# Moving the issue of the first projection's weight chunks and of the small constants out of the opening block

**Profile.** The page is one execution under the profiler, slowest core; times in us unless marked ns, Lnnn a source line. Parts: engine busy times, 40 slices in busy tenths (PEclk is TensorE's granted clock), DMA queues, the critical chain, the costliest instruction groups (busy, mean ns, idle before and its releaser), DMA issues. The chain is left out here.

```text
span 2636.5 us, 31771 instructions
## 1 busy us (share of the span) xinstructions
PE 2026.7 (77%) x12959; PEld 1112.6 (42%) x12959; DVE 697.2 (26%) x1856; ACT 407.2 (15%) x751; POOL 81.8 (3%) x87
## 2 busy tenths in 40 slices
PE   2976997768699999999379967777777464658785
PEld 1854474547433333333365732322222343535553
DVE  0155026862201010101425430000000335441112
ACT  1123113521100000000205210000000213111110
POOL 0000000000000000000100000000000000001111
PEclk7988998989699999999788979999999686769998
DMA  8210239951399999999420139999999320229996
GB/s 287 64 33 17 80 134 385 357 210 64 135 379 366 392 381 397 381 402 389 170 87 1 49 151 421 420 421 420 420 419 409 114 80 1 80 103 412 399 405 260
DMA packets 178348, 665.44 MB, mean 252 GB/s; under 512 B 19948, under 2 KB 63761, under 8 KB 141332
## 3 DMA queue, kind: packets, MB, share of 16 engines
q1 hardware_dynamic: 163128, 625.49, 61.1%
q0 software_dynamic: 10944, 23.09, 2.4%
q10 hardware_dynamic: 4124, 14.72, 1.4%
HBM read 653.78 MB, written 26.23 MB: 258 GB/s over the span
## 5 line engine op out<-in xcount | busy, mean ns | idle before, releaser
L2080 PE MATMUL PS<-ring,AREA 128*64 128x512 f32 x1792 | 414.6, 604 | 127.4 <-DMA ring<-moe_w_down_in 40.2
L1821 PE MATMUL PS<-ring,AREA 128*32 128x512 f32 x4608 | 511.3, 599 | 0.7 <-DMA ring<-moe_w_up_in 0.7
L132 PE MATMUL PS<-ring,AREA 128*128 128x256 f32 (+2 forms) x1496 | 334.0, 386 | 10.0 <-PEq L88 10.0
L132 PEld LDWEIGHTS PS<-ring,AREA 128*128 128x128 f32 x1496 | 286.8, 193 | 55.9 <-issue 17.3
L2080 PEld LDWEIGHTS PS<-ring,AREA 128*64 128x64 f32 x1792 | 142.4, 138 | 362.9 <-issue 345.0
L1821 PEld LDWEIGHTS PS<-ring,AREA 128*32 128x32 f32 x4608 | 145.2, 111 | 329.3 <-issue 323.4
L530 PE MATMUL PS<-IDENT,AREA 128*128 128x128 f32 (+1 forms) x286 | 60.0, 400 | 187.7 <-PEq L88 187.7
L2093 PE MATMUL PS<-ring,AREA 128*64 128x256 f32 x1024 | 119.9, 388 | 22.7 <-DMA ring<-w_gate_in 14.0
L530 PEld LDWEIGHTS PS<-IDENT,AREA 128*128 128x128 f32 (+1 forms) x286 | 54.8, 214 | 193.0 <-issue 192.5
L132 PE MATMUL PS<-AREA 128*64 128x128 f32 (+5 forms) x616 | 126.2, 366 | 5.9 <-ACT AREA L768 3.1
L132 PE MATMUL PS<-AREA,ring 128*128 128x512 f32 (+1 forms) x336 | 118.5, 516 | 14.6 <-PEq L88 14.6
(11 more groups left out here) (336 smaller groups left out, 1632.5 us busy)
## 6 DMA issues: line engine op xcount, KB each, us to landing
ring<-moe_w_gate_in SPq DMA_DIRECT2D x128, 1024.0 KB, 8.6
ring<-moe_w_up_in SPq DMA_DIRECT2D x128, 1024.0 KB, 9.9
ring<-moe_w_down_in SPq DMA_DIRECT2D x128, 1024.0 KB, 8.7
ring<-ada_w_in SPq DMA_DIRECT2D x48, 1024.0 KB, 10.4
ring<-w_gate_in SPq DMA_DIRECT2D x32, 1024.0 KB, 9.8
ring<-w_up_in SPq DMA_DIRECT2D x32, 1024.0 KB, 10.3
ring<-w_down_in SPq DMA_DIRECT2D x32, 1024.0 KB, 10.2
ring<-w_ada_in SPq DMA_DIRECT2D x24, 1024.0 KB, 8.4
```

The costliest lines, as they stand in the source:

```text
L132: ins = pe.matmul(out, left, right, start=first and i == 0, stop=last and i == len(pairs) - 1, skip_group_check=True)
L1821: ins = pe.matmul(K.PS[32 * j:32 * j + 32, bank, :], left[:, k, b * P + 32 * j:b * P + 32 * j + 32], w[i // 2][:, i % 2, half * 512:half * ...
L2080: ins = pe.matmul(K.PS[i * C:i * C + C, first_bank + half, :], left[:, (2 * c + k) * P + i * C:(2 * c + k) * P + i * C + C], pair[i][:, k, ...
```

**Timings so far.**

| What | Value |
|---|---|
| Median of 3 runs | 2632.14 us (2626.57 to 2635.97) |
| Profiled execution, its own time | 2638.27 us |
| Profiled execution, its span | 2636.5 us |
| TensorE busy | 2026.7 us, 77% of the span |
| VectorE busy | 697.2 us, 26% |
| ScalarE busy | 407.2 us, 15% |
| DMA moved | 665.44 MB, mean 252 GB/s |

**Reference program.**

```python
w_ada, b_ada = ada_w[layer], ada_b[layer]
mod = (jax.nn.silu(c) @ w_ada + b_ada)[:, None, :]
mod_c = (jax.nn.silu(c_ctx) @ w_ada + b_ada)[None, None, :]
sh1, sc1, g1, sh2, sc2, g2 = jnp.split(mod, 6, axis=-1)
csh1, csc1, cg1, csh2, csc2, cg2 = jnp.split(mod_c, 6, axis=-1)
h = rms_norm(x, norm_mix_g[layer]) * (1.0 + sc1) + sh1
hc = rms_norm(xc, norm_mix_g[layer]) * (1.0 + csc1) + csh1
...
y, yc = even_layer_mixer(h, hc, even_w_in[j], ...)
```

**Change tried.** The opening's `feed` is told 2 instead of 8 chunks, so it issues chunks 6 and 7 and ends. The turn block behind it gets a sync part that issues two more chunks (8 and 9). The first projection's sync part issues four more (10 to 13), then all of `K.rest`, and then does its own `feed` of 6 as before.

```diff
@@ project
         @block.sync
         def _(sp):
+            if beside:
+                beside["sync"](sp)
             K.feed(sp, n_chunks)
@@ other_constants
+    def sync(sp):
+        K.feed(sp, 4)
+        for dst, src in K.rest:
+            sp.dma_start(dst, src).then_inc(K.rest_loaded, 16)
+
...
-    return {"at": 3, "tensor": tensor, "vector": vector, "scalar": scalar}
+    return {"at": 3, "sync": sync, "tensor": tensor, "vector": vector, "scalar": scalar}
@@ opening
         @block.sync
         def _(sp):
-            K.feed(sp, M.n)
-            for dst, src in K.rest:
-                sp.dma_start(dst, src).then_inc(K.rest_loaded, 16)
+            K.feed(sp, 2)
@@ turn
-def turn(K, tiles, n, source, drain, banks=8):
+def turn(K, tiles, n, source, drain, banks=8, feed=0):
...
+        @block.sync
+        def _(sp):
+            K.feed(sp, feed)
+
@@ modulated
-    turn(K, tiles, KT, lambda t, k: K.YN[:, t, k * P:k * P + P], drain)
+    turn(K, tiles, KT, lambda t, k: K.YN[:, t, k * P:k * P + P], drain, feed=2 if normed else 0)
```

**Outcome.** The kernel now needs 0.96% less time.

The changed kernel takes 2607.69 us, the median of 5 runs (2603.22 to 2608.81), against 2632.14 us before. The ratio is 0.9904, with a 95% interval from 0.9883 to 0.9925: about 25 us less, between 20 and 31. The profiled execution took 2605.28 us of its own, with a span of 2603.5 us.

The account below looks back on a forecast made before the run. The sync engine's list of issues was taken to bound the kernel at the opening's barrier. 2632.1 us less 26.4 for the idle time and 1 for an earlier last chunk gave 2604.7, predicted as 2605, 8 times in 10 between 2597 and 2613.

Parts of the forecast that it names:

- the sync engine's list of issues held the barrier: End of the opening: the barrier waits for the sync engine's issues; moving them behind it saves 26.4 us.
- the opening's last chunk would land 1 us earlier: Opening: without projection chunks sharing the DMA engines, its last chunk lands about 1 us earlier, between nothing and 2.4.
- chunks 8 and 9 and the constants would be there in time: First projection: chunk 8 arrives in time; constants end near 68 us, needed near 86; no moved chunk comes late.
- all behind it only shifts: Behind the moved loads: the same ring feeds everything six chunks ahead, so it only shifts, with no further gain or loss.
- The route to a slower kernel, a projection at 1.2 GHz: First projection: new pauses leave it at 1.2 GHz, 83 us more, about 2688 us; chance of any slower kernel 0.02.

Follow-up runs that it names:

- all six kernels: The kernel before (2635.35 us beside the variants), the changed kernel (2607.69 us in another set), and the four other variants.
- four other variants: Changed kernel with, in the opening again: constants alone (2609.74 us); chunks 8 to 13 alone (2612.94); constants, then those chunks (2624.01); or constants issued five times (2700.44).

**Why the prediction was right.**

The main cause of the gain is the barrier at the end of the opening. The sync engine went on issuing DMAs there until 61.7 us, 25.9 us after the last arithmetic, and every engine waited: VectorE's idle time ahead of the next block was 26.42 us before and 0.39 us after the change. The forecast was 2605 us (2597 to 2613) from 2632.1; 2607.7 were measured.

- That the sync engine's list of issues held the barrier: right. With the constants alone put back into the opening their issues ran from 18.5 to 40.2 us and the next block started at 40.7 us, 5.7 us later than in the changed kernel; with the six chunks alone put back it started at 41.6, 6.6 us later. In the kernel before the two lists stood one behind the other: 5.6 us of the chunks' behind the arithmetic, 20.3 us of the constants', and 0.5 us from the last issue to the next block. With one of the lists gone, the other costs only some 6 us, since most of it runs beside the opening's own work.
- What made the list so long was in part the data, which the forecast did not say. The last two chunks took 2.92 us each to issue, with no slot to wait for, where one took 0.37 with few under way. The constants took 20.3 us behind the chunks and 17.8 us alone; most of the difference lies in their first two issues, 1.11 and 1.77 us against 0.25 and 0.33. By these figures some 8 us of the 26.4 were the DMA engines' pace and some 18 the issues' own time, an estimate.
- That the opening's last chunk would land 1 us earlier once no chunks were queued behind it: this step failed. TensorE began on it at 32.11 us against 32.37, and the whole kernel was already 0.43 us earlier at its first transpose; with the six chunks put back behind it, it began at 32.05. In all six kernels TensorE began on it 14.2 to 14.6 us after its issue, whether six chunks, the constants or nothing was issued behind it. Chunks behind it on the same queue took nothing from it. This agrees with the Trainium skill, "DMA: Bandwidth & Descriptors", section "Queues, rings and completion order", by which each DMA engine takes the descriptors of one ring in their order.
- Other small gains, which the sum did not have, filled the place of that microsecond; that the sum came out so near is luck to this extent. The last chunk's 16 matmuls took 1.07 us instead of 1.94, at a granted clock of 0.98 (2.4 GHz) instead of 0.50 (1.2 GHz). Of the four other variants one had the full clock there and three the half, so this is not shown to be an effect of the change. The transposes took 5.30 us instead of 6.15, at a granted clock of 0.69 instead of 0.59, behind 2.28 us of TensorE's idle time instead of 28.32. In the four other variants, behind 7.8 us of idle time or more, they took 6.35 to 6.52 at 0.55 to 0.57.
- That chunks 8 and 9 and the constants would be there in time: right. The projection's first matmul waited 1.50 us at the block's start, as before (1.46), and not for a chunk; the last constant's issue ended at 70.6 us (forecast: about 68) and TensorE came to them at 85.0. The projection lasted 84.5 us in both kernels, though the DMA rate in its first 21 us rose from 52 to 279 GB/s.
- That all behind it only shifts: supported. At the end of the projection the changed kernel is 28.0 us ahead; the medians differ by 24.5 us, with an interval of 20 to 31 that holds 28. With the constants issued and waited for five times over in the opening, the barrier came 67.4 us later than in the kernel before, and the whole grew by 65.1 us (59.6 to 70.6). Whether the 3.5 us between 28.0 and 24.5 are scatter or a small loss further on can't be told: runs of the kernel before lie up to 11 us apart, and in the two profiled runs the lead grew to 33.0 us instead.
- The route to a slower kernel, a projection at 1.2 GHz, did not come: its granted clock was 1.00 of 2.4 GHz, before and after.

**What to carry to other kernels.**

Where blocks end in a barrier of all engines, the engine that issues the DMAs has a finishing time too: look for an idle gap that no data explains and add up the issues of that engine. See too which of them are slow because transfers are under way: the six chunks took 18.4 us of issue in the opening and 6.4 us in the changed kernel, spread over two later blocks. Move issues that nobody needs yet into a block whose arithmetic is long (here 84 us of matmuls took 22 us of issues at no cost), and issue only what is consumed in the short one. Before adding up the gain of several moves, see which of them already hide behind the block's own work: here either list alone in the opening costs about 6 us and both together 26.4. Check the granted clock before a shorter time of a few matmuls is put down to a change.

**What the runs showed of the hardware.**

Small DMAs are dear to issue for what they move. Issued alone, two passes of the constants moved 3.93 MB in 42.65 us, 92 GB/s, with the DMA engines busy 0.49 of the time, and one pass took about 18 us of issue, some 0.5 us for each of its 38 DMAs. The Trainium skill, "DMA: Bandwidth & Descriptors", section "Issuing engines are not separate DMA queues", calls the time that a sequencer needs to start a DMA usually small relative to the DMA. For these constants, taken together, the trace shows otherwise: the DMA engines were busy for 0.49 of the two passes, 10.4 us for each, less than its 18 us of issue. At the 348 GB/s that the chunks reached, 1.97 MB would move in 5.7 us.

The issue of a large DMA is short only while few are under way: 0.37 us for a chunk at the shortest in the kernels before and after, but, with the six chunks issued behind the constants and all their slots free, 2.92 us in the median and 13.8 us for the six, and a chunk then landed 11.9 us after its issue in the median. At 348 GB/s a chunk of 1.05 MB takes 3.0 us, so the issuing engine was slowed to about the pace of the DMA engines, and a barrier behind it waits for that.

TensorE's granted clock differed from kernel to kernel at the same place: the 16 matmuls on the opening's last chunk took 1.07 us at 0.98 to 1.00 of 2.4 GHz and 1.93 or 1.94 us at 0.50.
